# An order by tile for the sequence's mix, with tile 0's routing ahead of tile 1's last product

## The chip, the core and the metric

The kernel runs on one NeuronCore of a Trainium2 chip. The metric is the device time of one execution in microseconds (us). Its five instruction streams are TensorE (PE in the profile; its weight loads are PEld), VectorE (DVE), ScalarE (ACT), GpSimd (POOL) and SyncE (SP, which here only issues DMAs). They meet through semaphores: an instruction can wait for a count and can raise one.

## The reference

Two transformer blocks run one after the other on 256 tokens of width 1024, each of two layers, all in float32. The change lies in the first block. Each of its layers computes, for the sequence h (and in layer 0 also for 256 context tokens):

```
xn   = modulate(rms_norm(h))
p    = xn @ w_in
o    = differential attention of q, k, v (keys and values also of the context)
mix  = (sigmoid(g0) * attn_norm(o) + sigmoid(g1) * pool + sigmoid(g2) * conv) @ w_out
h    = h + mod2 * mix
xn2  = modulate(rms_norm(h))
h    = h + mod5 * peer_ffn(xn2)
```

peer_ffn projects each token to 8 heads of two queries of 128 (xn2 @ w_q, 2048 columns), scores them against two sets of 128 keys per head, takes the best 16 of each, then the best 16 of the 256 sums, softmaxes them into gates, gathers the 16 chosen rows of a table u and of a table v (16384 rows of 1024 each), and returns the sum over all 128 chosen experts of gate * gelu(x . u) * v.

## The kernel before

The 256 tokens are two tiles of 128 partitions. Weights come in chunks of 512 columns (2 MB) that alternate between two slots w[0] and w[1]; a slot's next load waits on SP's queue until PE has made the last product of the chunk before (load_w, L202). DMAs of one queue are issued in the program's order. PSUM (ps) has 8 banks of 512 columns.

**The mix** (mix_sp, mix_pe, mix_act, mix_dve, layers 0 and 1). After the attention, PE makes four gate products (L656: chunk 0 for tiles 0 and 1, chunk 1 for tiles 0 and 1). ACT turns them into tanh (L691), after DVE has normed the attention's output for both tiles (att_norm_dve, L939 to L944). DVE forms the sigmoid and merges (L704, L714, L715). When all four quarters are merged, PE transposes both tiles (L248), ACT copies the transposes (L256), and PE makes the four products with w_out (L234), again chunk by chunk. Behind each, DVE adds the product times the modulation row to h (L968, L969); behind the last one of a tile come ACT's sum of squares (L314), DVE's mean (L325), POOL's power -0.5 (L320), and DVE's scale and shift (L327, L328). In layer 1 PE also makes one small product for a bias of the second block between the chunks (bias_pe, L2153); its two tables of 64 KB and 0.5 KB are loaded by bias_sp (L2140, L2141), a call of its own on SP ahead of the expert stage. Its result goes through DVE (L2157) and memory back to the chip.

Stages are closed by end and after: each engine marks its end, and the next stage waits for the marks of all four.

**The expert stage of the sequence** (peer_sp, peer_pe, peer_act, peer_dve, peer_pool; called peer00 in layer 0 and peer10 in layer 1). PE transposes the normed tiles (L248) and ACT copies them (L256). A query i, 0 to 15, is the product of 128 columns of w_q with both tiles (L1900, 256 columns moving, 16 PE instructions); ACT copies it out (L1971). The scores of a step (tile and head) are two products of 128 columns (L1914). DVE ranks them (route_dve, L1991 to L2029), and needs ACT's exponential (L1987) to finish the gates (L2031, L2032). The first step's routing stands alone; that of each later step is spread over the dots of the step before. The expert order is u rows of 32 experts first, then v and u in turn. POOL gathers one row per token for one expert with an indirect DMA (L2132) into a ring of 16 slots in `big` (10 in peer00), DVE makes the dot with the token (L2101), PE sums the v rows (L1961).

PE issues all 16 queries before it enters the loop over the experts: two, the scores of step 0, four, the scores of step 1, ten. ACT's order is:

```
        for i in range(16):
            act.wait_ge(self.pe, name, "q", i)
            act.inc(act.e.copy(p["qT"][:, :, i, :], ...), name, "q out", i)
            if i == 3:
                self.gate_exp_act(act, name, p, 0)
        for at, (kind, e) in enumerate(self.peer_order()):
            yield at
            if kind == "u":
                if e % TOPK == 11 and e // TOPK + 1 < STEPS:
                    self.gate_exp_act(act, name, p, e // TOPK + 1)
```

In peer00 a second program, the context's attention and mix, is woven into the loop (it begins with ACT's copy L1642 and PE's product L1399); peer10 stands alone. Between layers runs peer01, the context's expert stage.

## Time and profile before

| | |
|---|---|
| median of 3 runs | 3790.22 us (3789.51 to 3791.14) |
| span of the profiled execution | 3786.1 us, first to last instruction |
| its own time beside the span | the median lies 4.1 us above this span |
| mean granted TensorE clock | 0.925 |
| busy | PE 3085.9, PEld 1349.7, DVE 1978.6, POOL 1527.8, ACT 367.0 us |
| gather of u and v rows | 1536 indirect DMAs, 805.40 MB |
| layer 0: first gate product, last query's end | 492.76, 621.33 us |
| layer 1: first gate product, last query's end | 2514.52, 2645.35 us |

A row of the timeline has a start, a duration, the engine, the line in kernel.py, the operation and, in brackets, how long the engine sat idle before it and what released it. A DMA's row on SP's queue is its issue; landing times stand apart. "x32" means that 32 instructions stand in one row, and its duration runs from the first start to the last end. A 1.00 clock is 2.4 GHz, 0.50 is 1.2 GHz.

### The profile page before, as it was taken

The numbers are of one execution on the slowest core, as the hardware profiler recorded it, in microseconds if no ns is written. First come the engines' busy times: TensorE is split into PE (matmuls) and PEld (weight loads), VectorE is DVE, ScalarE is ACT, GpSimd is POOL, SyncE is SP. The second block draws the span as 40 slices with busy tenths as digits, with TensorE's granted clock in tenths as the row PEclk, the third lists the DMA queues.
The fourth block names the chain that finished last, engine by engine and source line by source line (L and its number), as shares of the span: only waits on it lengthen the run. The fifth ranks groups of instructions, "written<-read, shape, count | busy, mean of one in ns | idle before, by whom it ended". The sixth has DMA issues, their size and how long they took to land.

```text
span 3786.1 us, 31001 instructions
## 1 busy us (share of the span) xinstructions
PE 3085.9 (82%) x11474; PEld 1349.7 (36%) x11474; DVE 1978.6 (52%) x4448; ACT 367.0 (10%) x923; POOL 1527.8 (40%) x1579
## 2 busy tenths in 40 slices
PE   7999887778988987688888889888466666798897
PEld 4484445233532325222222224446011111144343
DVE  0051447767776635666666623355777777223132
ACT  1000321110000001000000000131000000012111
POOL 0010004646665662666666641002677777500000
PEclk9999998879999988899999989999889898899999
DMA  6274137979999997999999987416999999942322
GB/s 270 99 292 169 72 128 300 358 252 392 410 408 410 405 385 273 362 412 411 411 412 412 412 344 281 171 68 261 371 409 409 409 407 397 361 164 82 113 89 100
DMA packets 257376, 1125.52 MB, mean 297 GB/s; under 512 B 29636, under 2 KB 34980, under 8 KB 238024
## 3 DMA queue, kind: packets, MB, share of 16 engines
q0 software_dynamic: 221184, 805.40, 54.1%
q1 hardware_dynamic: 32456, 312.82, 21.2%
q10 hardware_dynamic: 3584, 5.31, 0.4%
q8 instruction: 90, 1.47, 0.2%
q14 instruction: 62, 0.51, 0.0%
HBM read 1117.06 MB, written 6.37 MB: 297 GB/s over the span
## 4 chain that ended last, share of the span: by engine, by line
PE 44%; DMA 26%; DVE 17%; POOL 7%; issue 4%; ACT 3%; DVEq 0%; SPq 0%; ACTq 0%; POOLq 0%
DMA big<-in_u,xT 17%; PE ps L234 16%; DMA big<-in_v,xT 7%; POOL big L2132 7%; DVE big L2101 6%; PE ps L1961 5%; PE ps L1900 5%; PE ps L656 4%; PE ps L1399 2%; PE ps L670 1%; PE ps L1517 1%; PE ps L1435 1%; DVE small L910 1%; PE ps L387 1%; PE ps L587 1%
## 5 line engine op out<-in xcount | busy, mean ns | idle before, releaser
L1961 PE MATMUL ps<-big,bc 128*32 128x512 f32 x3072 | 1074.1, 671 | 344.1 <-DMA big<-in_v,xT 330.5
L2101 DVE CUSTOM_DVE_ANT_0 big<-big,ps 128x1024 f32<-128x1024 f32 x768 | 926.5, 1215 | 427.6 <-DMA big<-in_u,xT 423.8
L2132 POOL DMA_INDIRECT big<-in_u,xT x768 | 729.2, 950 | 611.9 <-issue 163.5
L2132 POOL DMA_INDIRECT big<-in_v,xT x768 | 727.8, 948 | 281.6 <-issue 187.1
L234 PE MATMUL ps<-w,xT 128*128 128x512 f32 x1408 | 615.0, 598 | 8.8 <-ACT xT L256 6.0
L1961 PEld LDWEIGHTS ps<-big,bc 128*32 128x32 f32 x3072 | 194.8, 116 | 1102.0 <-DMA big<-in_v,xT 733.6
L234 PEld LDWEIGHTS ps<-w,xT 128*128 128x128 f32 x1408 | 268.4, 192 | 346.6 <-issue 334.0
L524 POOL TENSOR_TENSOR small<-small 128x32 f32<-128x32 f32 (+1 forms) x8 | 33.2, 4154 | 374.4 <-DVE small L495 250.6
L1900 PE MATMUL ps<-tmp,w 128*128 128x256 f32 x768 | 172.5, 387 | 2.0 <-ACT tmp L256 2.0
L656 PE MATMUL ps<-w,xT 128*128 128x512 f32 x384 | 167.1, 594 | 1.7 <-ACT bb L755 0.9
L1900 PEld LDWEIGHTS ps<-tmp,w 128*128 128x128 f32 x768 | 148.7, 195 | 24.0 <-ACT tmp L256 3.2
L2355 POOL TENSOR_TENSOR small<-small 128x8 f32<-128x8 f32 (+2 forms) x10 | 12.0, 1197 | 318.5 <-DVE small L2315 157.7
L950 POOL TENSOR_TENSOR small<-small 128x8 f32<-128x8 f32 x4 | 6.5, 1634 | 325.0 <-DVE small L941 325.0
L1295 PE MATMUL ps<-w,merged 128*128 128x512 f32 x256 | 124.7, 613 | 8.0 <-DVE tmp L1347 7.5
L1987 ACT ACTIVATE xT<-xT 128x16 f32<-128x16 f32 x48 | 14.8, 308 | 1008.3 <-DVE xT L2014 1008.3
L656 PEld LDWEIGHTS ps<-w,xT 128*128 128x128 f32 x384 | 72.4, 190 | 90.9 <-issue 88.0
L1399 PE MATMUL ps<-w,tmp 128*128 128x512 f32 x192 | 94.5, 630 | 11.1 <-DMA w<-in_w_in 8.5
L1304 PE MATMUL ps<-merged,w 128*128 128x256 f32 x384 | 103.3, 401 | 0.0
L1919 PE MATMUL ps<-ident,xT 128*32 128x32 f32 x384 | 18.4, 233 | 99.6 <-DVE xT L2043 99.5
L1435 PE MATMUL ps<-w,tmp 128*128 128x512 f32 x192 | 91.6, 616 | 8.5 <-DMA w<-in_w_in 8.5
L1517 PE MATMUL ps<-tmp,w 128*128 128x256 f32 x384 | 92.4, 392 | 0.0
L1304 PEld LDWEIGHTS ps<-merged,w 128*128 128x128 f32 x384 | 68.2, 193 | 60.3 <-issue 53.4
(305 smaller groups left out, 2783.4 us busy)
## 6 DMA issues: line engine op xcount, KB each, us to landing
w<-in_w_in SPq DMA_DIRECT2D x58, 2048.0 KB, 9.2
bc<-in_w_mod SPq DMA_DIRECT2D x21, 2048.0 KB, 10.6
w<-in_w_conv SPq DMA_DIRECT2D x24, 1536.0 KB, 9.1
w<-in_peer_wq SPq DMA_DIRECT2D x12, 2048.0 KB, 9.3
w<-in_w_out SPq DMA_DIRECT2D x10, 2048.0 KB, 8.1
w<-in_conv_out_w SPq DMA_DIRECT2D x6, 2048.0 KB, 8.7
big<-in_u,xT POOLq DMA_INDIRECT x768, 10.5
big<-in_v,xT POOLq DMA_INDIRECT x768, 10.8
```

Of the source, the lines that this page charges most:

```text
L234: ins = pe.e.matmul(self.ps[0:rows, b, :], lhs(k, tile), self.wk(s, kc)[:, k, :], start=k == 0, stop=k == kc - 1)
L387: pe.e.matmul(self.ps[32 * g:32 * g + 2, bank, 0:P], cT[:, 2 * k:2 * k + 2], w[:, k, g * P:(g + 1) * P], start=k == 0, stop=False)
L656: ins = pe.e.matmul(self.ps[:, self.gate_bank(n, product, c, i), :], self.lhs(k, tile), self.wk(s)[:, k, :], start=k == 0, stop=k == KC - 1)
L1295: ins = pe.e.matmul(self.ps[:, 6 + i, :], xT[:, k, i * P:(i + 1) * P], proj_w[:, k, :], start=k == 0, stop=k == KC - 1)
L1304: ins = pe.e.matmul(place[g], conv_w[:, k, g, :], xT[:, k, :], start=k == 0, stop=k == KC - 1)
L1399: ins = pe.e.matmul(self.ps[:, bank, :], lhs(k, i), self.wk(s)[:, k, :], start=k == 0, stop=k == KC - 1)
L1435: ins = pe.e.matmul(self.ps[:, bank, :], lhs(k, i), self.wk(s)[:, k, :], start=k == 0, stop=k == KC - 1)
L1517: ins = pe.e.matmul(self.ps[:, bank, 0:SEQ], view[:, k, g, :], rhs(k), start=k == 0, stop=k == KC - 1)
L1900: ins = pe.e.matmul(self.ps[:, 5 + i % 3, 0:256], self.wk(c % 2)[:, k, g * P:(g + 1) * P], p["xT"][:, k, :], start=k == 0, stop=k == KC - 1)
L1961: ins = pe.e.matmul(self.ps[32 * g:32 * g + 32, 2 + half, :], p["diag"][part % 2][:, 256 * g + 32 * m:256 * g + 32 * m + 32], p["ring"][:, ...
L2101: dve.inc(dve.e.tensor_tensor_reduce(out=row, in0=row, in1=p["xc"], scale=1.0, scalar=0.0, op0=ALU.mult, op1=ALU.add, accum_out=p["hid"][t ...
L2132: ins = pool.e.indirect_dma_start(p["ring"][:, slot, :], None, table, bass.IndirectOffsetOnAxis(index, 0))
```

## The change

The gate products go tile by tile (tile 0's two chunks, then tile 1's), and so do the merges; tile 0 is transposed between the third and the fourth. The products with w_out have the order (tile 0, chunk 0), turn of tile 1, (0, 1), (1, 0), and the fourth, (1, 1), is moved into peer_pe, behind tile 0's transposes, its queries 0 and 1 and the scores of step 0. The queries 0 to 3 are made per tile with 128 moving columns, 0 to 3 for tile 0, then, once tile 1 is normed, 0 to 3 for tile 1, then 4 to 15 for both tiles, 20 items in all. Tile 1's residual and norm stand on DVE behind the routing of step 0, on ACT behind query item 3, and its power on POOL behind the first four gathers. The first 256 columns of w_q are loaded once more, early, into `big` (1 MB); the keys (1 MB) and the norm's rows go to other places and are loaded ahead of w_out. In layer 1 bias_sp is called inside peer_sp, behind the load of w_q's chunk 0; bias_pe stands behind product (1, 0), and PE waits for DVE's copy of it ahead of query item 2. The waits for "attended" and "mixed" are gone; the instructions wait for the data they read.

```diff
     def mix_sp(self, sp, l):
 
         self.gated_sp(sp, l, 0, None)
+        self.first_q_in.inc(sp.e.dma_start(self.first_w(), self.columns("peer_wq", l, 0)[:, :, 0:2 * P]), "first wq", l)
         self.after(sp, ("att", l))
         self.mods_stored(sp, l, range(2, 6))
         self.load_row(sp, 0, self.mod_row(l, 0)(2), "gate2", l, 0)
-        self.norm_sp(sp, f"norm2{l}0", (3, 4, 5), self.d["norm2_g"][l:l + 1, :], self.mod_row(l, 0, 3))
+        self.expert_rows_sp(sp, l, f"norm2{l}0")
+        self.keys_in.inc(sp.e.dma_start(self.peer_views()["keys"], self.d["keysT"][l]), f"peer{l}0", "keys")
         self.residual_sp(sp, f"mix{l}", "w_out", l, 1)
+    def first_w(self):
+        return self.big[:, 2, 0:2 * D].rearrange("p (k n) -> p k n", k=KC)
+    def mixT(self):
+        return self.big[:, 1, 2 * D:4 * D].rearrange("p (k t) -> p k t", k=KC)
...
+    def mix_turn_pe(self, pe, l, tile):
+        pe.wait_ge(self.dve, ("gated", l, 0), "merge", 1, tile)
+        for half in range(2):
+            for j in range(4):
+                k = 4 * half + j
+                ins = pe.e.transpose(self.ps[:, 4 + 2 * tile + half, j * P:(j + 1) * P], self.merged[:, tile, k * P:(k + 1) * P], self.ident[:, :])
+            pe.inc(ins, f"mT{l}", "turn", 2 * tile + half)
+    def mix_product_pe(self, pe, l, tile, c):
+        pe.wait_ge(self.w_in[c], "w", f"mix{l}", c)
+        pe.wait_ge(self.act, ("gated", l, 0), "tanh", c, tile)
+        pe.wait_ge(self.act, f"mT{l}", "turned", 2 * tile + 1)
+        for k in range(KC):
+            ins = pe.e.matmul(self.ps[:, 2 * tile + c, :], self.mixT()[:, k, tile * P:(tile + 1) * P], self.wk(c)[:, k, :],
+                              start=k == 0, stop=k == KC - 1)
+        pe.inc(ins, f"mix{l}", "mm", c, tile)
+    def mix_pe(self, pe, l):
+        name = ("gated", l, 0)
         self.after(pe, ("att", l))
-        self.gated_pe(pe, l, 0, tiles, None)
-        self.end(pe, f"attended{l}")
-        self.after(pe, f"attended{l}")
-        self.transposed_pe(pe, f"mT{l}", lambda t: self.merged[:, t, :], len(tiles))
-        pe.wait_ge(self.act, f"mT{l}", "turned", 2 * len(tiles) - 1)
-        self.linear_pe(pe, f"mix{l}", self.lhs, tiles, 2, self.dve, beside=lambda c: l and not c and self.bias_pe(pe))
-        self.end(pe, f"mixed{l}")
+        for tile in range(2):
+            for c in range(2):
+                pe.wait_ge(self.w_in[c], "w", name, "gate", c)
+                for k in range(KC):
+                    ins = pe.e.matmul(self.ps[:, 2 * tile + c, :], self.lhs(k, tile), self.wk(c)[:, k, :], start=k == 0, stop=k == KC - 1)
+                pe.inc(ins, name, "gate", c, tile)
+                if tile and not c:
+                    self.mix_turn_pe(pe, l, 0)
+        self.mix_product_pe(pe, l, 0, 0)
+        self.mix_turn_pe(pe, l, 1)
+        self.mix_product_pe(pe, l, 0, 1)
+        self.mix_product_pe(pe, l, 1, 0)
+        if l:
+            self.bias_pe(pe)
...
+    def gate0_act(self, act, l, tile, c):
+        name = ("gated", l, 0)
+        if tile:
+            act.wait_ge(self.dve, "att normed", l)
+        act.wait_ge(self.pe, name, "gate", c, tile)
+        act.inc(act.e.activation(self.gate0_at(tile, c), self.ps[:, 2 * tile + c, :], ACT.Tanh, scale=0.5), name, "tanh", c, tile)
+    def mix_act(self, act, l):
         self.after(act, ("att", l))
-        act.wait_ge(self.dve, "att normed", l)
-        self.gated_act(act, l, 0, tiles, None)
-        self.end(act, f"attended{l}")
-        self.after(act, f"attended{l}")
-        self.transposed_act(act, f"mT{l}", len(tiles), self.xT)
-        self.expert_norm_act(act, f"norm2{l}0", f"mix{l}")
-        self.end(act, f"mixed{l}")
+        self.gate0_act(act, l, 0, 0)
+        self.gate0_act(act, l, 0, 1)
+        self.gate0_act(act, l, 1, 0)
+        self.mix_turned_act(act, l, 0)
+        self.gate0_act(act, l, 1, 1)
+        self.mix_turned_act(act, l, 1)
+        self.expert_norm_act(act, l, 0)
...
+    def mix_dve(self, dve, l):
         self.att_norm_dve(dve, l)
         dve.mark("att normed", l)
-        self.gated_dve(dve, l, 0, tiles, None, False)
-        self.end(dve, f"attended{l}")
+        self.mix_merge_dve(dve, l, 0)
         dve.wait_ge(self.row_in[0], "row", "gate2", l, 0)
         self.expert_gain_dve(dve, f"norm2{l}0")
-        def beside(c, i):
-            if c:
-                self.expert_norm_dve(dve, f"norm2{l}0", i)
-            elif l and i:
-                self.bias_dve(dve)
-        self.residual_dve(dve, f"mix{l}", tiles, lambda tile: self.bc[:, 0, :], beside)
-        self.end(dve, f"mixed{l}")
+        self.mix_merge_dve(dve, l, 1)
+        self.mix_residual_dve(dve, l, 0, 0)
+        self.mix_residual_dve(dve, l, 0, 1)
+        self.expert_norm_dve(dve, f"norm2{l}0", 0)
+    def mix_last_dve(self, dve, l):
+        self.mix_residual_dve(dve, l, 1, 1)
+        self.expert_norm_dve(dve, f"norm2{l}0", 1)
...
+    def query_items(self, stream):
+        if stream:
+            return [(i, 0, 2) for i in range(16)]
+        return [(i, tile, tile + 1) for tile in range(2) for i in range(4)] + [(i, 0, 2) for i in range(4, 16)]
+    def last_query(self, stream, chosen, tile):
+        return max(n for n, (i, t0, t1) in enumerate(self.query_items(stream)) if i in chosen and t0 <= tile < t1)
...
         keys = self.peer_views()["keys"]
         for c in range(4):
-            self.load_w(sp, c % 2, [(self.wk(c % 2), self.columns("peer_wq", l, c))], (name, "q", 4 * c + 3), name, c)
+            last = self.last_query(stream, range(4 * c, 4 * c + 4), 1)
+            self.load_w(sp, c % 2, [(self.wk(c % 2), self.columns("peer_wq", l, c))], (name, "q", last), name, c)
+            if c == 0 and l:
+                self.bias_sp(sp)
             if c == 1:
                 sp.wait_ge(self.dve, f"norm2{l}{stream}", "normed")
-                self.keys_in.inc(sp.e.dma_start(keys, self.d["keysT"][l]), name, "keys")
+                if stream:
+                    self.keys_in.inc(sp.e.dma_start(keys, self.d["keysT"][l]), name, "keys")
                 self.load_row(sp, 0, row(5), name, "gate")
...
+        items = self.query_items(stream)
+        def tokens_turned(tile):
+            for half in range(2):
+                for j in range(4):
+                    k = 4 * half + j
+                    ins = pe.e.transpose(self.ps[:, (2 if tile else 4) + half, j * P:(j + 1) * P], self.merged[:, tile, k * P:(k + 1) * P], self.ident[:, :])
+                pe.inc(ins, f"{name} xT", "turn", 2 * tile + half)
+            pe.wait_ge(self.act, f"{name} xT", "turned", 2 * tile + 1)
+        def query(n):
...
-            if not g:
+            if stream or n > 1:
                 pe.wait_ge(self.w_in[c % 2], "w", name, c)
-            if i >= 3:
-                pe.wait_ge(self.act, name, "q out", i - 3)
+                w = self.wk(c % 2)
+            else:
+                pe.wait_ge(self.first_q_in, "first wq", l)
+                w = self.first_w()
...
-        for i in range(2):
-            query(i)
+        if stream:
+            pe.wait_ge(self.dve, f"norm2{l}{stream}", "normed")
+            self.transposed_pe(pe, f"{name} xT", lambda t: self.merged[:, t, :], 2)
+            pe.wait_ge(self.act, f"{name} xT", "turned", 3)
+        else:
+            pe.wait_ge(self.dve, f"norm2{l}0", "normed", 0)
+            tokens_turned(0)
+        for n in range(2):
+            query(n)
         scores(0)
-        for i in range(2, 6):
-            query(i)
-        scores(1)
-        for i in range(6, 16):
-            query(i)
+        if stream:
+            for n in range(2, 6):
+                query(n)
+            scores(1)
+            for n in range(6, 16):
+                query(n)
+        else:
+            self.mix_product_pe(pe, l, 1, 1)
+            if l:
+                pe.wait_ge(self.dve, "line")
+            for n in range(2, 4):
+                query(n)
+            scores(1)
+            pe.wait_ge(self.dve, f"norm2{l}0", "normed", 1)
+            tokens_turned(1)
+            for n in range(4, 20):
+                query(n)
...
-        self.transposed_act(act, f"{name} xT", 2, p["xT"])
-        for i in range(16):
-            act.wait_ge(self.pe, name, "q", i)
-            act.inc(act.e.copy(p["qT"][:, :, i, :], self.ps[:, 5 + i % 3, 0:256].rearrange("p (t n) -> p t n", t=2)), name, "q out", i)
-            if i == 3:
-                self.gate_exp_act(act, name, p, 0)
...
+        if stream:
+            self.transposed_act(act, f"{name} xT", 2, p["xT"])
+            for n in range(4):
+                query(n)
+            self.gate_exp_act(act, name, p, 0)
+            for n in range(4, 16):
+                query(n)
+        else:
+            tokens_turned(0)
+            for n in range(2):
+                query(n)
+            self.gate_exp_act(act, name, p, 0)
+            for n in range(2, 4):
+                query(n)
+            self.expert_norm_act(act, l, 1)
+            tokens_turned(1)
+            for n in range(4, 20):
+                query(n)
...
-        dve.wait_ge(self.pe, f"{name} xT", "turn", 3)
+        def tokens(tile):
+            for half in range(2):
+                dve.inc(dve.x.tensor_copy(self.ps[:, half, :], self.merged[:, tile, half * BANK:(half + 1) * BANK]))
+        if stream:
+            dve.wait_ge(self.pe, f"{name} xT", "turn", 3)
+        else:
+            tokens(0)
         if ahead:
             dve.inc(dve.x.memset(self.bc[:, 5, BANK:BANK + SEQ + 2], 0.0))
         for a in range(2):
             dve.inc(dve.x.memset(p["diag"][a], 0.0))
+        if not stream:
+            self.mix_residual_dve(dve, l, 1, 0)
+            if l:
+                self.bias_dve(dve)
         alone(self.route_dve(dve, l, name, p, 0))
+        if not stream:
+            self.mix_last_dve(dve, l)
...
+            if at == 4 and not stream:
+                self.expert_norm_pool(pool, f"norm2{l}0", 1)
+            if at == 6 and not stream:
+                pool.wait_ge(self.pe, f"mix{l}", "mm", 1, 1)
...
     def bias_sp(self, sp):
         hot, rel = self.tmp[0:N_BUCKETS, 2, :], self.small[0:N_BUCKETS, 32:36]
-        self.after(sp, "attended1")
+        sp.wait_ge(self.dve, ("gated", 1, 0), "merge", 1, 1)
         self.tables_in.inc(sp.e.dma_start(hot, self.d["bucket_hot"]))
...
         self.layer1_sp(sp)
-        self.bias_sp(sp)
         self.peer_sp(sp, 1, 0, self.mod_row(1, 0))
...
-        self.after(act, "mixed1")
-        act.wait_ge(self.stored, "line stored")
         alone(self.peer_act(act, 1, 0))
         self.end(act, "peer10")
+        act.wait_ge(self.stored, "line stored")
         self.second_setup_act(act)
```

## Rows read from the trace of the kernel before

**Rows 1.** The page, the chain that ended last, by engine.
```profile
PE 44%; DMA 26%; DVE 17%; POOL 7%; issue 4%; ACT 3%; DVEq 0%; SPq 0%; ACTq 0%; POOLq 0%
```

**Rows 2.** Chain of waits, layer 0, 480 to 640: start, duration, what.
```profile
492.76 27.72 PE ps L656 x64
...
559.97 1.98 PE ps L248 x8
...
562.61 8.73 PE ps L1900 x32
...
586.76 34.55 PE ps L1900 x160
...
621.33 0.37 ACT bb L1971
```

**Rows 3.** Waits, 540 to 625: total us, times, longest us.
```profile
DVE xT L2031 <- ACT xT L1987: 8.5, 1, 8.5
```

**Rows 4.** Timeline of DVE, 505 to 623.
```profile
505.33 1.22 DVE L944 TENSOR_TENSOR big<-big,small 128x1024 f32<-128x1024 f32 x1
...
547.05 0.69 DVE L968 TENSOR_TENSOR tmp<-ps,bc 128x512 f32<-128x512 f32 x1 [5.45 <-PE ps L234]
...
550.50 1.28 DVE L327 SCALAR_TENSOR_TENSOR merged<-h,small,bc 128x1024 f32<-128x1024 f32 x1 [0.66 <-POOL small L320]
...
551.82 1.22 DVE L328 TENSOR_TENSOR merged<-merged,bc 128x1024 f32<-128x1024 f32 x1
...
572.54 0.30 DVE L1991 MAX8 xT<-ps 128x8 f32<-128x128 f32 x1 [8.15 <-PE ps L1914]
...
589.13 1.22 DVE L2101 CUSTOM_DVE_ANT_0 big<-big,ps 128x1024 f32<-128x1024 f32 x1 [4.52 <-DMA big<-in_u,xT]
...
622.03 0.16 DVE L2031 RECIPROCAL xT<-xT 128x1 f32<-128x1 f32 x1 [8.51 <-ACT xT L1987]
```

**Rows 5.** Timeline of POOL, 580 to 590: the first and the sixth gather.
```profile
582.91 1.15 POOL L2132 DMA_INDIRECT big<-in_u,xT  x1 [25.57 <-DVE xT L2031]
...
589.34 0.94 POOL L2132 DMA_INDIRECT big<-in_u,xT  x1 [0.30 <-issue]
```

**Rows 6.** Chain of waits, layer 1, 2514 to 2652.
```profile
2514.52 27.72 PE ps L656 x64
...
2562.92 0.95 PE ps L2153 x2
...
2645.35 0.37 ACT bb L1971
```

**Rows 7.** Timeline of PE; between, min/median/max ns of L820's eight.
```profile
485.77 1.16 PE L820 MATMUL ps<-big,bc 128*128 128x128 f32 x8 [0.67 <-ACT bc L885]
...
L820 PE MATMUL ps<-big,bc x8: 275/275/377, 485.8 to 486.7; 128*128 128x128 f32 x8
...
553.72 1.04 PE L248 MATMUL ps<-ident,merged 128*128 128x128 f32 x8
```

**Rows 8.** Timeline of SP's DMA issues, layer 1, 2528 to 2546.
```profile
2528.52 14.07 SPq L202 DMA_DIRECT2D w<-in_w_out  x2
...
2545.21 0.42 SPq L2141 DMA_DIRECT2D small<-in_rel_bias  x1
```

**Rows 9.** DMA issues of SP (506, 594 and 2545 us): size, us to landing.
```profile
w<-in_w_out SPq DMA_DIRECT2D x1, 2048.0 KB, 7.8
...
w<-in_peer_wq SPq DMA_DIRECT2D x1, 2048.0 KB, 10.9
...
small<-in_rel_bias SPq DMA_DIRECT2D x1, 0.5 KB, 5.2
```

**Rows 10.** Windows: busy time (instructions) of each engine, then clock, DMA share, GB/s.
```profile
556.00:560.00 4.00, 0.03 (x1) 0.03 (x1) 2.66 (x3) 0.52 (x2) 0.55 (x1) 0.87 0.96 410
560.00:562.00 2.00, 1.94 (x8) 1.53 (x8) 0.00 (x0) 1.67 (x4) 0.00 (x0) 0.50 0.77 193
...
564.00:566.00 2.00, 2.00 (x7) 1.54 (x6) 0.39 (x1) 0.00 (x0) 0.00 (x0) 0.56 0.68 279
```

More of the change, by code:

```diff
@@ L326, in expert_norm_dve @@
         dve.wait_ge(self.pool, name, "rstd", tile)
[L327 to L328 removed]
+        dve.inc(dve.x.scalar_tensor_tensor(out=out, in0=self.h[:, tile, :], scalar=s, in1=gain, op0=ALU.mult, op1=ALU.mult))
+        dve.inc(dve.x.tensor_tensor(out, out, shift, ALU.add), name, "normed", tile)
         if tile:
@@ L1967, in peer_act, with tokens_turned, query @@
         name, p = f"peer{l}{stream}", self.peer_views()
-        self.transposed_act(act, f"{name} xT", 2, p["xT"])
-        for i in range(16):
-            act.wait_ge(self.pe, name, "q", i)
-            act.inc(act.e.copy(p["qT"][:, :, i, :], self.ps[:, 5 + i % 3, 0:256].rearrange("p (t n) -> p t n", t=2)), name, "q out", i)
-            if i == 3:
-                self.gate_exp_act(act, name, p, 0)
+        def tokens_turned(tile):
+            for half in range(2):
+                act.wait_ge(self.pe, f"{name} xT", "turn", 2 * tile + half)
+                act.inc(act.e.copy(p["xT"][:, 4 * half:4 * half + 4, tile * P:(tile + 1) * P],
+                                   self.ps[:, (2 if tile else 4) + half, :].rearrange("p (k t) -> p k t", k=4)), f"{name} xT", "turned", 2 * tile + half)
+        def query(n):
+            i, t0, t1 = self.query_items(stream)[n]
+            act.wait_ge(self.pe, name, "q", n)
+            act.inc(act.e.copy(p["qT"][:, t0:t1, i, :], self.ps[:, 5 + n % 3, t0 * P:t1 * P].rearrange("p (t n) -> p t n", n=P)), name, "q out", n)
+        if stream:
[16 more added lines that the diff above has]
+                query(n)
         for at, (kind, e) in enumerate(self.peer_order()):
@@ L2084, in peer_dve @@
             tile, part, step, k = e // P, e // PART, e // TOPK, e % TOPK
-            if e % P == 0:
-                for half in range(2):
-                    dve.inc(dve.x.tensor_copy(self.ps[:, half, :], self.merged[:, tile, half * BANK:(half + 1) * BANK]))
+            if e == P or stream and not e:
+                tokens(tile)
             if k == 0:
```

115 lines of the change are left out of this document (61 added, 54 removed).

## The prediction

> **What bounds the kernel now.** I read the page's chain first: PE holds the largest share, DMA and DVE follow [rows 1]. So I went to the two stretches that the diff edits, the sequence's mix and the start of its expert stage in layer 0 and layer 1, and followed the chain of waits there [rows 2]. The reader should see an almost pure PE chain: four gate products (27.72 us), the turn, the four products of the mix, a late turn of tile 1 at 559.97, then two, four and ten queries, and behind the tenth of these one ACT copy at 621.33. The waits name who stood behind that: DVE's L2031, the end of the routing of head 1, sat 8.5 us for ACT's exponential L1987 [rows 3], which ACT's program puts behind all the query copies. DVE's timeline agrees [rows 4]: its dots began at 589.13, it was through the ranking of head 1 at 622.03 - 8.51 = 613.5, and went on at 622.03. The first gather left at 582.91 [rows 5], yet nothing after 622 follows from it. So the last query's end is the **anchor**: what the change does to 621.33, and to 2645.35 in layer 1 [rows 6], it does to the end. The new ACT program still copies all queries (20 now) before that exponential.
>
> **Layer 0, the mix.** All products and queries stay; one of 512 columns costs 27.44 / 4 = 6.86 us. Tile 0's attention norm ends at 506.6 (L944 [rows 4]), its merges take about 4 us and lie beside the third gate product, so the turn of tile 0 (0.9 us, 1.04 with its tail [rows 7]) goes between the third and the fourth without waiting. The gates and this turn end at 492.76 + 27.44 + 0.9 = 521.1; before, the turn had still to come then. But w's chunk 0 is now released by the third gate product (513.3), not the second. Issued 0.3 later (in layer 1 it left at 2528.52 [rows 8], behind a product that ended at 2514.52 + 13.72) and landing in 7.8 us [rows 9], it comes at 521.4: no cover is left. Three products (20.6) and tile 1's turn (0.9) give 542.9. Chunk 1 lands at about 529.1, just as the second product wants it. Tile 0's residual and norm take 6.0 us from L968 at 547.05 to L328's end at 553.04 [rows 4]; from 536.3 on they end at 542.3, hidden by the third product. Were that gone, each us would be on the path.
>
> **Layer 0, tile 0's routing.** Turn and copies about 1.9 (2.64 at half clock, from 559.97 to 562.61 [rows 2]), then two half-width queries. A full one costs 34.55 / 10 = 3.45. The trace has no half query; its floor is half, 1.73, its ceiling 3.45, nothing saved. The nearest row is L820, the same instruction at 128 columns: eight in 1.16 us, the first 0.377 [rows 7], so (1.16 - 0.377) / 7 = 0.112 apart, times 16 is 1.8. I take that. The Trainium skill speaks against it ("TensorE: Matmul & The Clock Gate", section "Back-to-back issue gap"): in a stream the stationary loads also set the spacing, 81 ns at 128 columns against 56 alone. By that ratio, an estimate from the page, a half query costs 2.6, and six on the path would add 4.8 us per layer, 9.6 in all. L820 streams with its loads and shows none of it.
>
> So queries end at 542.9 + 1.9 + 3.6 = 548.4. Hand-over and scores took 1.2 (571.34 to 572.54), DVE starts to rank at 549.7; ranking to the first gather was 10.4 (572.54 to 582.91), so it leaves at 560.1 instead of 582.91. DVE is free at 560.3. Its token copies, memsets and a residual lie before 549.7, beside queries and scores.
>
> **Layer 0, tile 1.** Only now comes tile 1's last residual and norm, all of it in front of the remaining queries. Residual and square to the mean took 2.8 (547.05 to 550.50 less 0.66 [rows 4]): 563.1. POOL's power is queued behind four gathers, (589.34 - 582.91) / 5 x 4 = 5.2 us after 560.1 [rows 5]: 565.3. With 0.7 for it and 2.5 for the norm (550.50 to 553.04), tile 1 is ready at 568.5. PE finished the fourth product, queries 2 and 3 and the second scores by 561.0, and idles 7.5 us. Before, 5.2 us of idle left it at clock 0.50 from about 559.0 (0.87 over 556 to 560) to 565.8 (0.56 over 564 to 566) [rows 10]; the turn took 0.9 more, the next two queries 8.73 instead of 7.17. I charge the same 2.2 (range 0 to 3.5). Then: 568.6 + 2.6 (turn) + 4 x 1.8 + 1.5 (clock) + 12 x 3.45 = 621.3, and 0.3 for the tail: **621.6 against 621.33, +0.3**. The 22.8 us that the first gather wins end in DVE's wait for the exponential, which grows from 8.5 to about 29. Bounds: -2.5 (no clock loss) to +3.5 (loss doubled, or query weights late: the third chunk is released at 580.1 and wanted 13.8 later, the slowest such load took 10.9 [rows 9], so it has cover).
>
> **Layer 1.** The same path from 2514.52 [rows 6]: the third product ends 50.1 later, at 2564.6. Here PE's next instruction is bias_pe, which waits for two small tables. bias_sp, which loads them, has moved on SP's queue behind the load of query chunk 0, and that load waits for this very third product. Before, the second table left at 2545.21, ahead of the products, and the chain shows no wait for it [rows 6, 8]. Now: chunk 0 issued at 2564.9, the tables at 2565.3 and 2565.7. Price from below: 5.2 us from issue [rows 9], landing at 2570.9, PE idle 6.3. From above: behind 2 MB that land in 10.9, idle 11.3. The nearest row is the table load itself: 2545.21 + 5.2 = 2550.4. w_out's chunk 1, ahead of it on the queue, was issued at 2542.3 (2528.52 + 14.07 less its own 0.33) and at 7.8 it landed at 2550.1. The table landed with the big load ahead of it. So 2564.9 + 7.8 = 2572.7, idle **8.1**. Behind it queue tile 0's turn, both queries, scores, DVE's routing, POOL's first gather and tile 1's whole path; nothing absorbs it. The idle costs the clock again, about 2.2 as there [rows 10]. Sum: 2564.6 + 78.7 (layer 0's rest, 621.6 - 542.9) + 0.95 (bias product [rows 6]) + 8.1 + 2.2 = **2654.6 against 2645.35, +9.2**. Bounds +5.5 to +14.
>
> **Costed at nothing.** The stage barriers: each stood where a data wait ends last (the eight-transpose turn at 559.97 waits for tile 1's norm, barrier or not), so without them the same waits remain. The first 256 query columns (1 MB) and the keys load earlier, with SP idle and the norm rows ahead of them. ACT's wait for the stored line moves to the stage's end, long after it.
>
> **Sum.** +0.3 + 9.2 = +9.5 us. The profiled execution spans 3786.1; a run's median is 3790.22, 4.1 around it, which the change leaves alone. 3786.1 + 4.1 + 9.5 = 3799.7.
>
> **Rivals.**
> *No stall in layer 1.* The tables come early, or PE's wait is met some other way: layer 1 ends at 2644.3, -1.0; total about 3789.5, no change. For it: the tables are tiny. Against: the program's order, and the 2550.4 above. Chance 0.11. On this the Trainium skill ("DMA: Bandwidth & Descriptors", section "Queues, rings and completion order") says that each engine takes a queue's descriptors in order and that a transfer's signal lands only after the engine's earlier writes. The table's 5.2 us agree.
>
> *A partial price.* Tables at 5.2 us, little clock loss, layer 0 at -2: +3 to +7.5, about 3796. Chance 0.17.
>
> *More than the price.* Clock loss doubled at all three places: +14 to +17, about 3805. Chance 0.05.
>
> *Half queries bound by their weight loads.* If 128 columns save little, six on the path cost up to 1.65 more each, 9.9 per layer: 3799.7 + 19.8 = 3819.5. For it: a weight load per instruction stays. Against: L820's spacing. Chance 0.03. This is the page's rule above in its strongest form.
>
> *Faster: the gathers' start leads.* If the stage ran from its first gather, layer 0 would win 22.8 us and layer 1 about 12.5 (22.8 less 10.3 of stall and clock): about 3755. It decides if head 1's exponential need not wait for the last query copy. For it: POOL starts earlier. Against: the 8.5 us wait and the chain. Chance 0.04, and 0.02 for a gain of over 7.6 us some other way.
>
> The forecast case, +7.6 to +14, has 0.58.
>
> **Numbers.** A measurement of this kernel tells 0.2%, 7.6 us, from no change. Slower: 0.58 + 0.05 + 0.03 = 0.66; same: 0.11 + 0.17 = 0.28; faster 0.06. The range 3791 to 3808 leaves out the no-stall case, the gain and the dear half queries, 0.2 in all.
>
> **What would show it.** Right: first gathers near 560 and 2593; DVE's wait for the exponential of head 1 near 29 us in both layers; last queries near 621.6 and 2654.6; PE idle 8 us ahead of the bias product, for a DMA; PE idle 7 to 8 us ahead of tile 1's turn; spans from there to the end unchanged. Wrong: no idle at the bias product; dots running on before the last query; half queries over 2 us; or the stages after the anchors changing length.

## The result, and the profile after

The changed kernel takes 3805.38 us, the median of 4 runs (3801.16 to 3812.54), beside 3790.68 us for the kernel before in the same comparison (3789.51 to 3795.87): a ratio of 1.0034, 95% interval 1.0022 to 1.0046. The same changed kernel run again in a later comparison (below) gave 1.0018, 1.0008 to 1.0029. So it is slower, by 14.7 and by 6.3 us between the medians; the two intervals together reach from 3 to 17 us. The forecast was +9.5 us and 3799.7 us. The profiled execution spans 3800.3 us against 3786.1, +14.2.

The chain of waits of the changed kernel, layer 0, 480 to 640 us (start, duration, what), which answers to [rows 2]:

```profile
492.66 20.85 PE ps L1081 x48
513.53 7.91 DMA w<-in_w_out
...
529.50 13.80 PE ps L1070 x32
...
544.90 3.85 PE ps L1984 x32
...
568.51 1.98 PE ps L1968 x8
...
571.15 51.48 PE ps L1984 x256
...
622.66 0.37 ACT bb L2080
```

L1081 is now the gate product, L1070 the mix, L1984 the queries (two half ones in 3.85 us), L1968 tile 1's turn. The products of the mix that the chain shows end at 529.50 + 13.80 = 543.3, and yet the last query's copy starts at 622.66, against 621.33 before. The lead is gone between 544 and 571: PE turns tile 1 only at 568.51, 8.5 us later than before (559.97). The order of things on POOL (timeline, 555 to 640: start, duration, line, operation, idle before and its cause), beside [rows 5]:

```profile
560.21 1.15 POOL L2274 DMA_INDIRECT big<-in_u,xT  x1 [20.33 <-DVE xT L2157]
...
565.29 0.58 POOL L327 TENSOR_TENSOR small<-small 128x1 f32<-128x1 f32 x1
...
599.68 0.94 POOL L2274 DMA_INDIRECT big<-in_u,xT  x1 [0.30 <-issue]
625.19 0.94 POOL L2274 DMA_INDIRECT big<-in_u,xT  x1 [24.57 <-DVE xT L2239]
```

The gathers start 22.7 us earlier than before (582.91), then stand still for 24.57 us. DVE, for which POOL waits there, is itself waiting. Its timeline (first and twelfth dot product, the end of the routing of head 1, the thirteenth dot product), beside [rows 4]:

```profile
568.61 1.22 DVE L2239 CUSTOM_DVE_ANT_0 big<-big,ps 128x1024 f32<-128x1024 f32 x1 [0.15 <-DVE merged L336]
...
590.10 1.21 DVE L2239 CUSTOM_DVE_ANT_0 big<-big,ps 128x1024 f32<-128x1024 f32 x1
...
623.36 0.16 DVE L2157 RECIPROCAL xT<-xT 128x1 f32<-128x1 f32 x1 [30.69 <-ACT xT L2113]
...
623.70 1.21 DVE L2239 CUSTOM_DVE_ANT_0 big<-big,ps 128x1024 f32<-128x1024 f32 x1
```

The first dot product comes 20.5 us earlier than before (589.13), and the end of head 1's routing 1.3 us later (623.36 against 622.03). The waits of that stretch, DVE's and PE's (total us, times, longest), beside [rows 3]:

```profile
DVE xT L2157 <- ACT xT L2113: 30.7, 1, 30.7
```
```profile
PE ps L1968 <- DVE merged L336: 7.2, 1, 7.2
```

Layer 1, the same chain, beside [rows 6]:

```profile
2517.53 20.84 PE ps L1081 x48
...
2568.99 7.39 DMA small<-in_rel_bias
...
2576.42 1.86 PE ps L2295 x2
2578.28 1.91 PE ps L1968 x8
...
2580.86 5.20 PE ps L1984 x32
...
2608.45 51.70 PE ps L1984 x256
...
2660.18 0.37 ACT bb L2080
```

A DMA of half a kilobyte has entered the chain, and PE's waits name it. SP's timeline, beside [rows 8], tells why it comes late:

```profile
PE ps L2295 <- DMA small<-in_rel_bias: 8.3, 1, 8.3
```
```profile
2568.15 0.33 SPq L203 DMA_DIRECT2D w<-in_peer_wq  x1
2568.52 0.43 SPq L2282 DMA_DIRECT2D tmp<-in_bucket_hot  x1
2568.99 0.42 SPq L2283 DMA_DIRECT2D small<-in_rel_bias  x1
```

The table leaves 0.8 us behind the 2 MB load of query chunk 0, which leaves only when the third mix product has released the buffer (at 2568.1). From the layer's first gate product to the last query's copy it takes 2660.18 - 2517.53 = 142.65 us, before 130.83.

**The clock.** Windows of the changed kernel (busy time of PE, PEld, DVE, ACT, POOL, then the granted clock, DMA share, GB/s), beside [rows 10]:

```profile
568.00:576.00 8.00, 6.82 (x30) 6.42 (x31) 7.64 (x18) 1.44 (x3) 5.87 (x8) 0.50 0.95 350
576.00:578.00 2.00, 2.00 (x17) 2.00 (x16) 1.93 (x8) 0.27 (x1) 1.70 (x2) 0.83 1.01 414
```

The lower level (0.50, 1.2 GHz) holds through all of 568 to 576, over tile 1's turn and its first queries. Read us by us, it lasts from 563.0 to 576.7.

**Where the 14.2 us lie.** Marks that every kernel of this study has cut the profiled execution: the first gate product of layer 0, SP's load of in_pool_w in the stage behind layer 0's experts for the sequence (before 1240.23, after 1240.41), the first gate product of layer 1, and the first turn of the last stage (before 3317.58, after 3329.65). us of each stretch; "to exp" is the part up to the exponential of tile 1's head 1:

| kernel | layer 0 to exp | layer 0 to pool_w | to layer 1, nothing edited | layer 1 to exp | layer 1 to last stage | last stage |
|---|---|---|---|---|---|---|
| before | 128.95 | 747.5 | 1274.3 | 131.20 | 803.1 | 468.5 |
| after | 130.37 | 747.8 | 1277.1 | 143.02 | 812.1 | 470.7 |
| after, again | 129.51 | 749.5 | 1275.8 | 142.40 | 812.9 | 471.4 |
| tables early | 130.24 | 748.3 | 1279.7 | 130.74 | 801.1 | 471.8 |
| pow behind 2 gathers | 126.99 | 743.5 | 1274.5 | 141.96 | 811.1 | 470.5 |
| PE kept busy | 126.94 | 746.7 | 1276.4 | 141.24 | 812.1 | 471.3 |
| tile 1's norm first | 118.96 | 734.1 | 1279.9 | 119.89 | 788.7 | 470.8 |
| exponential alone | | 746.7 | 1279.9 | | 795.5 | 470.9 |
| woven | | 733.9 | 1278.0 | | 779.7 | 471.2 |
| before, woven | | 743.7 | 1274.0 | | 801.3 | 470.4 |
| norm first, woven | | 739.5 | 1275.8 | | 786.7 | 470.3 |
| woven, pow, PE kept busy | | 730.3 | 1274.8 | | 776.3 | 471.0 |

Of +14.2, the edited stretches hold +0.3 (layer 0) and +9.1 (layer 1). The other 4.9 lie in two stretches in which nothing was edited. The middle one varies between 1274.0 and 1279.9, and a good part of that comes with no edit at all: up to layer 1 the changed kernel, the same again and the first experiment's are one program, and theirs are 1277.1, 1275.8 and 1279.7. But both kernels with the old order have the shortest (1274.3 and 1274.0, the ten others 1274.5 and more), so a small share of the change in it is not ruled out. The last one is 470.3 to 471.8 in all eleven others, among them the woven form of the kernel before (470.4), so it was the first profile's 468.5 that was short.

### The profile page after: what moved, and what is told of

Read it like the earlier page. It is cut to its first block, busy times and chain, and to the rows that moved or that the text cites. A ratio compares the mean times of both kernels' runs of the same rounds, so it can differ in the third digit from the quotient of the medians.

```text
span 3800.3 us, 31251 instructions
## 1 busy us (share of the span) xinstructions
PE 3084.7 (81%) x11602; PEld 1359.3 (36%) x11602; DVE 1978.0 (52%) x4448; ACT 368.2 (10%) x931; POOL 1528.3 (40%) x1579
## 4 chain that ended last, share of the span: by engine, by line
PE 42%; DMA 26%; DVE 16%; POOL 8%; issue 4%; ACT 2%; DVEq 0%; SPq 0%; ACTq 0%; POOLq 0%
DMA big<-in_u,xT 17%; PE ps L236 15%; POOL big L2274 8%; DMA big<-in_v,xT 7%; PE ps L2064 5%; DVE big L2239 5%; PE ps L1984 4%; PE ps L664 3%; PE ps L678 1%; PE ps L1461 1%; PE ps L1081 1%; PE ps L1579 1%; PE ps L1070 1%; PE ps L1497 1%; DVE small L918 1%
## 5 line engine op out<-in xcount | busy, mean ns | idle before, releaser
L236 PE MATMUL ps<-w,xT 128*128 128x512 f32 x1280 | 559.8, 599 | 7.2 <-ACT xT L258 4.4
L236 PEld LDWEIGHTS ps<-w,xT 128*128 128x128 f32 x1280 | 244.5, 192 | 315.0 <-issue 304.3
L1984 PE MATMUL ps<-tmp,w 128*128 128x256 f32 (+1 forms) x832 | 166.5, 365 | 2.0 <-ACT tmp L2074 1.3
L1984 PEld LDWEIGHTS ps<-tmp,w 128*128 128x128 f32 x832 | 148.4, 200 | 20.5 <-ACT tmp L2074 2.2
L664 PE MATMUL ps<-w,xT 128*128 128x512 f32 x256 | 111.7, 594 | 0.9 <-ACT bb L763 0.9
L1579 PE MATMUL ps<-tmp,w 128*128 128x256 f32 x384 | 91.7, 390 | 0.0
L595 PE MATMUL ps<-xT,w 128*128 128x256 f32 x384 | 85.0, 381 | 1.4 <-DVE bb L626 1.4
```

Source lines behind the costliest of these rows:

```text
L236: ins = pe.e.matmul(self.ps[0:rows, b, :], lhs(k, tile), self.wk(s, kc)[:, k, :], start=k == 0, stop=k == kc - 1)
L595: ins = pe.e.matmul(self.ps[:, 3 * s + g, 0:n], view[:, k, g, :], self.xT[:, k, 0:n], start=k == 0, stop=k == KC - 1)
L664: ins = pe.e.matmul(self.ps[:, self.gate_bank(n, product, c, i), :], self.lhs(k, tile), self.wk(s)[:, k, :], start=k == 0, stop=k == KC - 1)
L1579: ins = pe.e.matmul(self.ps[:, bank, 0:SEQ], view[:, k, g, :], rhs(k), start=k == 0, stop=k == KC - 1)
L1984: ins = pe.e.matmul(self.ps[:, 5 + n % 3, t0 * P:t1 * P], w[:, k, g * P:(g + 1) * P], p["xT"][:, k, t0 * P:t1 * P], start=k == 0, stop=k = ...
```

## The experiments

The theory: the end of tile 1's last query is the anchor, since the exponential and the turn of the experts' ids stand behind it; layer 1 pays for two tables that load late. Lines of a diff are those of the changed kernel unless it is said otherwise. Experiments 2 and 3 were run once and are told by their profile. Every stretch is from one profile of its kernel; the two of the changed kernel differ by 1.7 us in layer 0 and by 0.8 in layer 1's whole stretch.

### 1. The tables early

```
 mix_sp, end:
+        if l:
+            self.bias_sp(sp)          # only the two table loads
 first query chunk, where bias_sp stood:
-                self.bias_sp(sp)
+                self.line_sp(sp)      # only the store of the line
```

> The changed kernel, but in layer 1 the two bias tables are loaded at the end of mix_sp, ahead of the load of query chunk 0. Theory (anchor at the last query, tables queued behind 2 MB): PE's 8.3 us of idle ahead of the bias product goes and with it about 3 us of half clock behind it, so layer 1's last query comes about 11 us earlier after the first gate product (142.7 down to 131.5), and the whole is 11 us below the changed kernel, about 3 us above before. Rival (the stall is absorbed, or the extra time lies elsewhere): layer 1 shortens by less than 3 us and the whole stays 10 us or more above before.

Measured: 3792.42 us (10 runs) beside 3791.97 for before, ratio 0.9998 (0.9987 to 1.0008). The tables leave behind w_out's loads, and the bias product (L2299 here) has no wait in front of it:

```profile
2553.18 0.42 SPq L2285 DMA_DIRECT2D small<-in_rel_bias  x1
```
```profile
2572.20 1.02 PE L2299 MATMUL ps<-tmp,small 32*4 32x512 f32 x2
2573.15 1.09 PE L1970 MATMUL ps<-ident,merged 128*128 128x128 f32 x8
2574.97 3.84 PE L1986 MATMUL ps<-tmp,big 128*128 128x128 f32 x32 [0.73 <-ACT tmp L2076]
```

Layer 1 gets back 12.3 us up to the exponential (143.02 to 130.74), 11.0 in its whole stretch: 8.3 of stall, and a clock loss that these rows price beside those of the changed kernel: bias product 1.86 against 1.02, turn 1.97 against 1.09, two half queries 5.20 against 3.85, 3.1 together; the 256 products from query item 4 on took 50.76 instead of 51.70, which is the remaining 0.9. With that the kernel is as fast as before, no faster: the interval reaches from 5 us below it to 3 above. Within that, the stall and its clock are all of the change's cost, and 22 us of earlier gathers are worth nothing in this order.

### 2. POOL's power behind two gathers

```
-            if at == 4 and not stream:
+            if at == 2 and not stream:
```

> The changed kernel, but POOL makes tile 1's power behind two gathers instead of four. Theory: the power was late by POOL's queue (ready at 563.2, made at 565.3), so tile 1's norm and the last query come 2 us earlier in each layer; the first two gathers keep their places. Rival (PE's later work is bound by something else, or the gathers lead): last query unchanged, or the later gathers moved by under a microsecond show in the whole.

Measured, one run: counted from the layer's first gate product, the exponential comes 3.4 us earlier in layer 0 and 1.1 earlier in layer 1, and the two stretches are 4.3 and 1.0 us shorter. PE's idle time ahead of tile 1's turn shrank by the same 1.9 us in both layers (7.20 to 5.33). In layer 0 the clock came back earlier as well (568 to 576 was at 0.50 throughout in the changed kernel, whose first gate product is 2.9 us earlier), and the 256 products took 50.27 us instead of 51.48. In layer 1 they took 51.54 against 51.70, behind the same 5.3 us of idle, and the two half queries behind the table stall took 6.29 instead of 5.20, which ate 1.1 of the gain. The stretches of one and the same kernel differ by 1.7 us (747.8 and 749.5), so the 0.9 beyond the 3.4 mean nothing.

```profile
568.00:576.00 8.00, 6.13 (x32) 0.57 0.91 324
576.00:584.00 8.00, 8.00 (x59) 1.00 1.02 407
```
```profile
571.83 50.27 PE ps L1984 x256
...
2603.51 51.54 PE ps L1984 x256
```

### 3. PE kept busy in its idle time

```
             scores(1)
+            for _ in range(28):
+                pe.e.matmul(self.ps[:, 5, 0:P], self.ident[:, :], self.ident[:, :], start=True, stop=True)
```

> The changed kernel, but PE fills the idle time ahead of tile 1's turn with 28 products of the identity with itself (about 6.3 us at full clock) into a free bank; the output is untouched. Theory (the idle costs the clock, and only that): granted clock stays 1.00 through tile 1's turn and half queries, these run at 1.8 us each, and the last query comes 3.5 us earlier in each layer, if the filler does not outlast the wait. Rival (half queries are dear by themselves, bound by their weight loads): the clock stays up but items 4 to 7 still take over 2.4 us each and the last query moves by under 1 us.

Measured, one run. PE's window over tile 1's turn and first queries (busy time, clock, DMA share, GB/s), and the chain, layer 0:

```profile
568.00:576.00 8.00, 6.70 (x58) 1.00 1.00 342
```

```profile
570.40 48.87 PE ps L1984 x256
```

With the clock at 1.00 the same 256 products take 48.87 us instead of 51.48; the turn took 1.98 in the changed kernel, where one at the upper level takes 1.04 [rows 7]. So the clock loss is 2.6 + 0.9 = 3.5 us in layer 0, and 51.70 - 48.87 + 0.9 = 3.7 in layer 1. Layer 0's exponential moves by 3.4; layer 1's by 1.8, its clock being only partly held up there: it fell to 0.50 from 2606.5 to 2609.9, though PE had idled only 0.93 us ahead of the turn. The whole stretches show 1.0 and nothing. One run can't say whether the rest was swallowed or is spread.

### 4. Tile 1's product, residual and norm ahead of tile 0's routing

The tables early, and PE multiplies tile 1's last chunk, DVE and ACT make its residual and norm, and POOL its power, before tile 0 is routed. Then tile 1 is ready when the queries of tile 0 end.

```
 mix_pe:       +        self.mix_product_pe(pe, l, 1, 1)
 peer_dve:     +        if not stream:
               +            self.mix_last_dve(dve, l)
                        alone(self.route_dve(dve, l, name, p, 0))
               -        if not stream:
               -            self.mix_last_dve(dve, l)
 peer_pe:      turn of tile 1 behind query 3, two queries, then scores(1)
 peer_pool:    power ahead of the first gather
```

> As e1_tables, and tile 1's last product, residual and norm stand ahead of tile 0's routing on PE, DVE, ACT and POOL again; the split queries stay. First gather 7 us later than in the changed kernel (567 instead of 560 in layer 0). Theory (the last query is the anchor, the gathers' start is not): PE has no idle of over 2 us between the gates and the last query, the last query of layer 0 comes at about 611 instead of 622.7, and the whole is about 22 us below before, near 3768. Rival (the gathers' start leads): slower than e1_tables by 7 us per layer, about 3808.

Measured: 3764.87 us, ratio 0.9926 (0.9907 to 0.9946). Its chain, layer 0, and POOL's first gather:

```profile
552.46 3.85 PE ps L1987 x32
...
557.36 3.57 PE ps L1987 x32
...
566.82 45.03 PE ps L1987 x224
...
611.87 0.37 ACT bb L2084
```
```profile
567.77 1.15 POOL L2276 DMA_INDIRECT big<-in_u,xT  x1 [13.30 <-DVE xT L2159]
```

The queries run through without a gap. The first gather is 7.6 us **later** than in the changed kernel and the last query 10.8 us earlier, and the stretches are 14.1 and 12.4 us shorter than the first experiment's, which shares the early tables. What moves the anchor moves the time; what moved the first gather alone did not.

### 5. The exponential alone

The tables early; ACT takes the exponential of tile 1's head 1 behind query 10.

```
 peer_act:          for n in range(4, 20):
                        query(n)
+                       if n == 10:
+                           self.gate_exp_act(act, name, p, 1)
 (and not again at its old place)
```

> The changed kernel with the tables' loads early, and the exponential of tile 1's head 1 taken on ACT behind the eleventh query copy in place of behind the last; nothing else moves. If the last query of PE is the anchor (my theory), DVE's wait for that exponential (30.7 us in the changed kernel) falls under 10 us, but the route of head 1 that it opens ends in the turn of the experts' ids, which PE takes only behind its last query, so DVE and the gathers stop there: the stretch behind the last query keeps its length, and the total is within 5 us of the kernel with early tables (3787 to 3795 us beside a before of 3791). If the wait of DVE for the exponential is what cost the time (rival), both layers gain up to 25 us each and the total is near 3750 us.

Measured: 3787.25 us beside 3793.69 for before in this comparison, ratio 0.998 (0.997 to 0.9989). DVE's waits of layer 0:

```profile
DVE xT L2235 <- PE ps L2005: 28.8, 1, 28.8
```

DVE's wait has changed its name and kept its length: it is now for PE's turn of the experts' ids (L2005), behind the last query. Layer 0's stretch stays within 1.6 us of the first experiment's, layer 1's is 5.6 shorter, where the expectation had it keep its length. In both layers DVE now makes sixteen dot products ahead of its long wait instead of twelve, some 4.6 us of work taken out from behind the last query; why only layer 1 kept all of it no run here shows. The exponential was only the first of two things behind the anchor.

### 6. Woven: nothing behind the last query

```
 peer_pe:           for n in range(4, 20):
                        query(n)
+                       if n == 12:
+                           turn_experts(0)
+                       if n == 13:
+                           scores(2)
 (and not again at their old places; tables and exponential as above)
```

> As the last one, and PE now also turns the experts' ids of tile 1 behind its thirteenth query and multiplies the scores of head 2 behind the fourteenth, in the middle of the query loop. Now nothing that DVE or the gathers need stands behind the last query. My theory: the queries end some 1 us later, but the first gather of tile 1's head 1 goes out some 20 us earlier, and of the 30 us that DVE waited in each layer 10 to 25 come back; total 3745 to 3775 us, 3757 the likeliest. Rival: the early gathers and dots are worth nothing, since side work of PE (the context's products behind the queries) or the gathers' own rate bounds the rest of the stage; then the total stays at the 3792 us of the early tables, or above.

Measured: 3754.09 us (3751.91 to 3759.13, 4 runs), ratio **0.9891** (0.9876 to 0.9907). The chain of layer 0:

```profile
573.20 27.17 PE ps L1986 x144
600.38 0.24 PE ps L2005 x8
600.61 3.65 PE ps L1986 x16
604.26 0.44 PE ps L2000 x4
604.71 20.74 PE ps L1986 x96
...
627.69 14.02 PE ps L1463 x32
641.72 10.94 DMA w<-in_w_in
```

and DVE's waits, 555 to 640, where the 30.7 us are gone:

```profile
DVE big L2247 <- DMA big<-in_u,xT: 8.3, 3, 4.8
DVE tmp L1766 <- ACT big L1472: 4.7, 1, 4.7
```

Two small insertions of 0.24 and 0.44 us, which make the last query's copy come 0.6 us later from the first gate product (130.45 against 129.87), gain 14.4 us in layer 0 and 21.5 in layer 1 against the first experiment. In layer 0 the path then goes over PE's queries, the context's product (L1463) and a load of its weights, so not all of the lead is kept.

### 7. The kernel before, woven

```
 before, peer_pe:   if i == 13 and not stream: turn_experts(0)
                    if i == 14 and not stream: scores(2)
 before, peer_act:  if i == 12 and not stream: self.gate_exp_act(act, name, p, 1)
```

> The kernel before with the same weave (exponential of head 1, turn of the ids and scores of head 2 inside tile 1's query loop). In the kernel before DVE waits 8.5 us for that exponential in each layer, as its first gathers go out at 582.9 us. If the early gathers of the change have a worth of their own once nothing waits behind the last query, this one gains less than the woven changed kernel does: at most 8.5 us per layer, 3774 to 3788 us. If the weave alone does it, it gains as much as the woven changed kernel, and the order that the change brought is worth nothing.

Measured: 3782.84 us, ratio 0.9968 (0.9958 to 0.9978). It gains 12 us by the ratio, of which its two edited stretches show 3.8 and 1.8. The profiles don't show the rest: the profiled run of this kernel lay 2.8 us above its median (3785.68), and that of the kernel before (3791.14) 2.6 us below its own in this comparison. The woven changed kernel gains 41 by the ratio. The difference, 9.8 us in layer 0 and 21.6 in layer 1 by the stretches, is what the change's early routing is worth once nothing waits behind the last query.

### 8. Norm first, woven

The fourth experiment's kernel, the exponential behind query 12, the turn and the scores behind 14 and 15.

> The kernel that puts tile 1's last product, residual and norm ahead of tile 0's routing (3764.87 us), with the weave (exponential behind the thirteenth query, turn of ids behind the fifteenth, scores of head 2 behind the sixteenth). Its DVE waits 8.5 us for the exponential in layer 0 and 8.3 us in layer 1. If that wait is on the path, up to 8 us come back in each layer: 3749 to 3763 us, 3755 the likeliest, and it beats the woven changed kernel unless that one's 7 us earlier gathers are worth more than the 9 to 11 us by which its queries end later. Rival: the 8.5 us are covered by PE's products for the context; no gain, 3765 us.

Measured: 3767.36 us, ratio 0.9927 (0.9913 to 0.994): no gain over the fourth experiment (0.9926). This expectation missed, and the rival's number held. The rival's reason, PE's products for the context, is not what these rows show. DVE's waits, 555 to 640, this kernel and then the fourth experiment's:

```profile
DVE big L2247 <- DMA big<-in_u,xT: 19.3, 6, 7.2
```
```profile
DVE big L2241 <- DMA big<-in_u,xT: 11.9, 4, 6.3
DVE xT L2159 <- ACT xT L2115: 8.5, 1, 8.5
```

The 8.5 us of waiting for ACT became 7.4 more of waiting for gathered rows. Layer 0's stretch even grew by 5.4 us, for which no row here gives the cause, layer 1's shrank by 2.0. The chain of layer 0 goes over the gathers where the woven kernel's goes over PE's queries; its longest piece:

```profile
577.42 17.41 DMA big<-in_u,xT
```

So here the first gather should count, and the numbers fit, though no run moves it alone: it leaves 7.2 us later than in the woven kernel (568.51 - 494.06 against 562.26 - 495.02, from the first gate product), and this kernel is 5.6 and 7.0 us behind that one in the two layers.

### 9. The changed kernel again

> The changed kernel once more, with nothing edited, to tell its spread from its cost. From its first profile: from the first gate product of layer 0 to that of layer 1 2024.9 us (before 2021.8), from there to the first product of the last stage 812.1 (before 803.1), behind it 470.7 (before 468.5). My theory: only layer 1's 9 us belong to the change (the table stall and its clock); it repeats within 1.5 us (810.6 to 813.6), while layer 0 comes anywhere between 2022 and 2028, as it does in the kernels with early tables, and the ratio to before stays between 1.002 and 1.005. Rival: layer 0's 3 us and the last stage's 2 us belong to the change as well; then they come again within 1 us.

Measured: 3800.82 us (3795.53 to 3805.64, 10 runs) beside 3794.48, ratio 1.0018 (1.0008 to 1.0029). Layer 1's stretch repeats (812.9), and the ratio lies a little below the expected 1.002 to 1.005. Layer 0 as a whole came again at 2025.3 and the last stage at 471.4, as the rival said too, so this run alone could not tell; the table does. Split at the load of in_pool_w, the unedited part ranges over 5.9 us among the twelve profiles.

### 10. Woven, with the power early and PE kept busy

Experiments 2, 3 and 6 in one.

> The woven kernel (3754.09 us), with the norm's pow behind two gathers in place of four, and 28 products on the identity in PE's idle time ahead of tile 1's turn, which keep its clock up. Each took 3.4 us off layer 0 up to the end of the queries alone. The woven kernel's path in layer 0 goes over PE (queries, context), so 2 to 6 us should come off there, while its path in layer 1 goes over the gathers, where two of them come 1 us later and PE's gain is worth nothing: 3747 to 3753 us, 3750 the likeliest. Rival: layer 0 goes over the gathers too; no gain, 3754 us or above.

Measured: 3747.15 us (3746.28 to 3751.3, 5 runs), ratio 0.9881 (0.9866 to 0.9896), the fastest of the study, though its interval overlaps the woven kernel's. Its stretches are shorter than the woven kernel's by 3.6 us in layer 0, as expected, and by 3.4 in layer 1, which was not expected to gain.

## Why the prediction was right

**The anchor.** Right, and it kept the forecast from a gain that did not come. DVE waited 30.7 us for the exponential in layer 0 (about 29 forecast), the first gather left at 560.21 (560.1), the last query's copy began at 622.66 (621.6). The rival that the gathers' start leads fell with the first and the fourth experiment. Its condition, though, was put too narrowly: it was to decide "if head 1's exponential need not wait for the last query copy". The fifth experiment met just that condition and changed the wait's name; the turn of the ids had to leave the anchor too. Of the 22.8 us per layer, 9.8 and 21.6 were then had.

**Layer 0, +0.3.** The stretch measures +0.3, the anchor +1.3; with 1.7 us between two profiles of one kernel, the match of the stretch is closer than it can be relied on. The steps: w's chunk 0 landed at 521.4 and held nothing back beyond that, as forecast; two half queries took 3.57 us in the fourth experiment's chain, 1.8 each.

**Half queries.** The Trainium skill ("TensorE: Matmul & The Clock Gate", section "Back-to-back issue gap") gives a stream of loads and products 81 ns at 128 columns against 56 alone, from which the prediction estimated 2.6 us for a half query. The 32 products of two took 3.57 us, 0.112 each, against 3.45 / 16 = 0.216 for a full one; the trace does not show the extra spacing in this float32 stream.

**Layer 1, +9.2.** The stretch measures +9.1, but the anchor +11.8, and the prediction held that what comes at the anchor comes at the end. The stretch matched because two errors cancelled: 2.6 us too little at the anchor, and 2.7 us that came back behind it. That is luck. In the six profiles of the new order in which the exponential still comes last, the part behind it is 1.0 to 3.1 us shorter than in the one profile of the kernel before; the cause stays open. The stall of 8.1 us was 8.3. The prediction took its landing from the load ahead of it: the 2 MB load issued at 2568.15 took 7.9 us, so it landed at 2576.05, and the half kilobyte behind it at 2576.38. In the first experiment the table landed in 5.4, and there too with a big load: w_out's chunk 1, issued at 2550.26, took 7.9 (2558.2), and the table, issued at 2553.18, came at 2558.6. In none of the twelve profiles does the table travel without 2 MB ahead of it, so how much of the 8.3 the 2 MB account for is not shown; even at its 5.2 from issue the prediction had 6.3 us of idle, since the table is issued only after the end of the product behind which PE waits for it. This is the one point where the Trainium skill ("DMA: Bandwidth & Descriptors", section "Queues, rings and completion order") bears on the outcome: an engine takes a queue's descriptors in order; the trace agrees.

**The clock, the term that was mis-sized.** 2.2 us were charged for each gap, from a gap of 5.2 us before. The prediction's own rows there, read as the runs are read here, give 0.9 + 1.6 = 2.5. Measured: 3.1 behind the stall, 3.5 ahead of tile 1's queries in layer 0 and 3.7 in layer 1. Against 2.2 that is 1.3 us too little at the anchor of layer 0, and 0.9 + 1.5 = 2.4 at that of layer 1; the anchors came 1.1 and 2.6 us later than forecast. In the kernel before the lower level held from 558.9 to 565.8, 6.8 us; here it held 13.7 us, over the turn and 5.5 us of queries. The longer gap (7.2 us) is not shown to be the reason: the second experiment has 5.3 us in both layers, and its loss by the same measure was 50.27 - 48.87 + 0.9 = 2.3 in layer 0 and 3.6 in layer 1. One row of the trace could not give the size of this term.

**The total.** 3805.38 against 3799.7, or +14.7 and, again, +6.3 by the medians against +9.5. The forecast lies between the two comparisons; by the ratios of the runs they give +12.9 and +6.8. That the stages behind would keep their length held for the code, not for each profile: two stretches without an edit brought 4.9 of the profile's 14.2 us. The barriers and the earlier keys, costed at nothing, were not tested by a run of their own; layer 0's stretch (+0.3, with 1.7 us of spread) leaves little room for them.

## What to carry to other kernels

Before giving a stage an earlier start, list everything that stands behind its anchor, not only the wait that the profile names: taking away one gave 1.6 and 5.6 us in the two layers, taking away all gave 14.4 and 21.5. And when a load is moved on a queue, look at what its issue now waits for and at what is issued just ahead of it: two small tables behind a 2 MB load that waited for a product cost PE 8.3 us and another 3.1 of clock, and moving two issues gave all of it back.

## What was not expected of the hardware

How long the granted clock stayed at its lower level behind a gap could not be read off the gap. Behind 5.2 us of idle it held 6.8 us in the kernel before; behind 5.3 us, in the second experiment, 6.8 us in layer 0 and 10.2 in layer 1; behind 7.2 us it held 13.7 us in both layers of the changed kernel and 10.2 in layer 1 of the first experiment. What sets that length stays open. Twenty-eight products without use, put into the idle time, kept the clock at 1.00 in layer 0; in layer 1 it fell once more for 3.4 us. The fastest and the slowest of the repeated runs of one kernel lay 0.5% apart on this core (3784.22 to 3803.47 for the kernel before in the last comparison), and stretches of unedited code 5.9 us apart, so that parts of a few us are better read between two marks close to the edit than from the span.
